# Two of every eight value chunks fetched by GpSimd with an indirect transfer, in a two-layer trunk with expert mixing

## The edit

Of every eight value chunks the third and the seventh (`BY_ROW = (2, 6)`) are no longer loaded by SyncE. GpSimd issues their transfer: an indirect DMA that reads, for each partition, the row of the value table whose number stands in `row_of`, a 128 x 2 tile of row numbers. The row numbers are made once in a layer by two `iota` and stepped by 1024 with a `tensor_scalar` once for every eight chunks after the first eight. The transfer is issued right after GpSimd has finished the chunk two before, so that it lands while the chunk between is split. The same bytes are moved, 64 of the 256 value chunks by the new way.

```diff
+        row_of = at("row_of", [P, 2], work + 53760, U32)
...
+        BY_ROW = (2, 6)
...
                 def load_raw(c, u):
+                    if u in BY_ROW:
+                        return
                     sp.wait_ge(lo_done, VC[l] + c - RAW + 1)
...
             def split_chunk(n):
                 slot, rslot, size = n % SPLIT, n % RAW, CHUNKS[n][3]
-                pool.wait_ge(raw_in[rslot], 16 * (n // RAW + 1))
+                if by_row(n):
+                    pool.wait_ge(rows_in, 16 * rows_before(n + 1))
+                else:
+                    pool.wait_ge(raw_in[rslot], 16 * loads(n))
...
+            def fetch_rows(l, u, done):
+
+                pool.wait_ge(lo_done, done)
+                pool.sem_inc(slot_free, 1)
+                pool.indirect_dma_start(raw[:, (VC[l] + u) % RAW], None, a["v"].rearrange("l c p n -> (l c p) n"),
+                                        bass.IndirectOffsetOnAxis(ap=row_of[:, u // 4:u // 4 + 1], axis=0))\
+                    .then_inc(rows_in, 16)
+
+            def next_rows(l, i):
+
+                pool.wait_ge(rows_next, BODIES * l + i)
+                pool.sem_inc(slot_free, 1)
+                pool.tensor_scalar(row_of[:], row_of[:], float(SPLIT * P), None, ALU.add).then_inc(rows_next, 1)
+                pool.wait_ge(rows_next, BODIES * l + i + 1)
+
-            def split_loop(first, free_sem, free_base, per_body, free_steps, start):
+            def split_loop(first, free_sem, free_base, per_body, free_steps, start, rows=None):
                 with pool.Fori(start, BODIES) as i:
+                    if rows is not None:
+                        next_rows(rows, i)
                     for u in range(SPLIT):
                         n0 = first + u
-                        pool.wait_ge(raw_in[n0 % RAW], 16 * (n0 // RAW + 1) + 16 * (SPLIT // RAW) * i)
+                        if rows is not None and u in BY_ROW:
+                            pool.wait_ge(rows_in, 16 * rows_before(n0 + 1) + 16 * len(BY_ROW) * i)
+                        else:
+                            fewer = sum(v % RAW == u % RAW for v in BY_ROW) if rows is not None else 0
+                            pool.wait_ge(raw_in[n0 % RAW], 16 * loads(n0) + 16 * (SPLIT // RAW - fewer) * i)
...
                         low(n0 + SPLIT * i, n0 % SPLIT, n0 % RAW, 1024)
+                        if rows is not None and u + 2 in BY_ROW:
+                            fetch_rows(rows, u + 2, n0 + 1 + SPLIT * i)
...
+                for k, u in enumerate(BY_ROW):
+                    pool.iota(row_of[:, k:k + 1], [[0, 1]], base=NKEY * NKEY * l + P * u, channel_multiplier=1)\
+                        .then_inc(rows_named, 1)
+                pool.wait_ge(rows_named, 2 * (l + 1))
+                pool.sem_inc(rows_next, 1)
                 for u in range(SPLIT):
                     split_chunk(VC[l] + u)
+                    if u + 2 in BY_ROW:
+                        fetch_rows(l, u + 2, VC[l] + u + 1)
 
                 split_loop(VC[l], v_done, 16 * FIRST_G[l], 32,
-                           [16 * (u // GROUP) - 16 for u in range(SPLIT)], 1)
+                           [16 * (u // GROUP) - 16 for u in range(SPLIT)], 1, rows=l)
```

More of the change, by code:

```diff
@@ L218, in build @@
         y_ready, y_out = sem("y_ready"), sem("y_out")
+        rows_named, rows_next, rows_in = sem("rows_named"), sem("rows_next"), sem("rows_in")
         block = ctx.enter_context(nc.Block())
@@ L276, in wait, with by_row, rows_before, loads @@
                 eng.wait_ge(s, value)
+        def by_row(n):
+            return CHUNKS[n][1] == "v" and CHUNKS[n][2] % SPLIT in BY_ROW
+        def rows_before(n):
+            return sum(by_row(k) for k in range(n))
+        def loads(n):
+            return sum(k % RAW == n % RAW and not by_row(k) for k in range(n + 1))
         def has_taken(eng, m):
```

## The program it belongs to

```python
def peer(h, wq, subkeys, u_tab, v_tab):
    ...
        idx = i1 * N_KEYS + i2            # 8 heads x 16 experts for each token
        gsm = jax.nn.softmax(best, axis=-1)
        ue = u_tab[idx]
        act = jax.nn.gelu(jnp.einsum('td,thkd->thk', xb, ue))
        ve = v_tab[idx]
        return jnp.einsum('thk,thkd->td', (gsm * act).astype(ve.dtype), ve)
```

## The kernel as it stood

| | before |
|---|---|
| time, median of 3 | 5239.62 us |
| profiled execution: span | 5241.2 us |
| PE busy | 4931.4 us (94%) |
| DVE busy | 3760.5 us (72%) |
| POOL busy | 2316.6 us (44%) |
| loads of value chunks, `raw<-in_v` | 256, 512 KB each, 3.8 us from issue to landing (median) |
| the three value matmul lines (L697 to L699) in the chain that ended last | 10% each |

### Profiler output for the unedited kernel

The page is one execution under the profiler, slowest core; times in us unless marked ns, Lnnn a source line. Parts: engine busy times, 40 slices in busy tenths (PEclk is TensorE's granted clock), DMA queues, the critical chain, the costliest instruction groups (busy, mean ns, idle before and its releaser), DMA issues.

```text
span 5241.2 us, 94771 instructions
## 1 busy us (share of the span) xinstructions
PE 4931.4 (94%) x34418; PEld 4750.1 (91%) x34418; DVE 3760.5 (72%) x7844; ACT 1018.1 (19%) x1512; POOL 2316.6 (44%) x1206
## 2 busy tenths in 40 slices
PE   6799999999998999999988899999999989999998
PEld 6768999989988999999986689999899889999998
DVE  6852598888884788888733326988888846666665
ACT  2142101232222111100133321112322221111111
POOL 3403455444333455555531134553344334655553
PEclk9889999999999999999998999999999999999999
DMA  5401233545546555555420112335455464445443
GB/s 201 143 13 61 91 122 113 142 135 156 157 124 197 188 181 181 200 195 180 171 62 28 33 57 95 123 112 146 132 156 154 129 193 150 171 158 176 167 158 109
DMA packets 545565, 715.24 MB, mean 136 GB/s; under 512 B 353793, under 2 KB 355553, under 8 KB 544642
## 3 DMA queue, kind: packets, MB, share of 16 engines
q1 hardware_dynamic: 175248, 533.93, 30.5%
q10 hardware_dynamic: 370034, 177.51, 11.5%
HBM read 540.67 MB, written 170.67 MB: 136 GB/s over the span
## 4 chain that ended last, share of the span: by engine, by line
PE 79%; DVE 12%; issue 4%; DMA 2%; ACT 1%; DVEq 1%; ACTq 1%; SPq 0%
PE acc L438 13%; PE acc L440 13%; PE acc L439 13%; PE acc L697 10%; PE acc L698 10%; PE acc L699 10%; DVE one_b L1402 4%; DVE one_a L1400 3%; PE aux L653 3%; DMA ag<-gate_s 1%; PE aux L496 1%; PE aux L603 1%; PE aux L567 1%; DVEq L1402 1%; PE aux L812 1%
## 5 line engine op out<-in xcount | busy, mean ns | idle before, releaser
L438 PE MATMUL acc<-a_hi,w_hi 128*128 128x320 f32 x5296 | 1690.9, 319 | 54.2 <-DVE a_lo L1182 33.4
L439 PE MATMUL acc<-a_lo,w_hi 128*128 128x320 f32 x5296 | 1656.1, 313 | 0.0
L440 PE MATMUL acc<-a_hi,w_lo 128*128 128x320 f32 x5296 | 1655.9, 313 | 0.0
L384 POOL TENSOR_TENSOR w_lo<-raw,w_hi 128x1024 fp32r<-128x1024 f32 (+1 forms) x601 | 1594.5, 2653 | 48.1
L410 POOL CAST w_hi<-raw 128x1024 fp32r<-128x1024 f32 x496 | 616.2, 1242 | 1999.1 <-PE acc L440 1211.1
L697 PE MATMUL acc<-a_hi,w_hi 128*128 128x320 f32 x4096 | 1276.6, 312 | 35.2 <-DVE a_lo L1423 35.2
L698 PE MATMUL acc<-a_lo,w_hi 128*128 128x320 f32 x4096 | 1269.4, 310 | 0.0
L699 PE MATMUL acc<-a_hi,w_lo 128*128 128x320 f32 x4096 | 1269.3, 310 | 0.0
L438 PEld LDWEIGHTS acc<-a_hi,w_hi 128*128 128x128 f32 x5296 | 1012.8, 191 | 61.1 <-issue 43.0
L439 PEld LDWEIGHTS acc<-a_lo,w_hi 128*128 128x128 f32 x5296 | 1013.4, 191 | 1.7 <-issue 0.5
L440 PEld LDWEIGHTS acc<-a_hi,w_lo 128*128 128x128 f32 x5296 | 1012.2, 191 | 0.0
(11 more groups left out here) (225 smaller groups left out, 3663.9 us busy)
## 6 DMA issues: line engine op xcount, KB each, us to landing
raw<-in_u SPq DMA_DIRECT2D x256, 512.0 KB, 3.6
raw<-in_v SPq DMA_DIRECT2D x256, 512.0 KB, 3.8
gate_s<-gates ACTq DMA_DIRECT2D x80, 1024.0 KB, 10.4
ag<-act_s SPq DMA_DIRECT2D x256, 320.0 KB, 4.0
ag<-gate_s SPq DMA_DIRECT2D x256, 320.0 KB, 4.4
act_s<-a_out ACTq DMA_DIRECT2D x168, 320.0 KB, 2.2
act_s<-tmp ACTq DMA_DIRECT2D x88, 320.0 KB, 3.1
w_mod_v<-in_w_mod SPq DMA_DIRECT2D x48, 512.0 KB, 3.6
```

Source lines behind the costliest of these rows:

```text
L384: pool.tensor_tensor(w_lo[:, slot, 0:size], raw[:, rslot, 0:size], w_hi[:, slot, 0:size].bitcast(F), ALU.subtract).then_inc(lo_done, 1)
L438: pe.matmul(out, wh, hi[:, k, n], start=(k == 0), stop=False)
L439: pe.matmul(out, wh, lo[:, k, n], start=False, stop=False)
L440: return pe.matmul(out, wl, hi[:, k, n], start=False, stop=(k == kt - 1))
```

## Timing with the edit

About level: a run takes 0.41% more time than it did.

The changed kernel took 5260.95 us (median, 5258.56 to 5267.09), the kernel before beside it 5238.72 us: a ratio of 1.0041, with a 95% interval of 1.0028 to 1.0055. It is slower by 22.2 us.

The account below looks back on a forecast made before the run. TensorE was taken as the bound in the second layer's value stage, with nothing reaching it; in the first layer a likely 0 to 4 us gain met about equal cost. Sum about zero: 5240 us, 8 times in 10 between 5222 and 5270 us.

Parts of the forecast that it names:

- The likeliest case: Whole kernel: 5240 us, a change of about zero; within 0.2% had a chance of 0.55.
- GpSimd's spare time: Second layer's value stage: GpSimd's 11.9 us wait per group of four pays for the fetches first; nothing reaches TensorE.
- the estimated 1 to 3 us: Second layer's value stage: estimated cost of a fetch to GpSimd, from its own instructions' length; no profile row priced it.
- a gain was forecast: First layer: two of eight GpSimd waits leave SyncE's queue, so some products' loads may start earlier; likely 0 to 4 us.
- The upper bound of that gain: First layer: at most 17 us, from TensorE's 17.0 us wait on VectorE's low parts.
- The step that failed: First layer: VectorE slows while GpSimd works, so more GpSimd work can cost about as much as the gain.
- The slower rival: First layer: 32 fetches each stretch a VectorE instruction 1.64 us, TensorE waiting: 52 us, 5292 us; slower by over 0.2%: 0.26.

## Afterwards

### Why the prediction was right in its range and wrong in its sum

The main cause of the measured +22.2 us lies in the first layer's value stage, whose loop runs in bodies of eight chunks. In each body VectorE also makes three reductions for the second layer's modulation. The third of them stands on a ring that sets the length of a body: SyncE waits for its result before it loads the next products, VectorE waits for these, TensorE for what VectorE makes of them, and VectorE's additions, with the next reductions behind them, for TensorE. The fetch of the third chunk put 0.81 us of waiting and 1.29 us of issue on GpSimd, and so GpSimd's split of that chunk moved into this reduction, whose first pass then took 2.84 us for 1.21 us (medians). A body grew from 57.75 to 59.55 us (medians); the 15 distances from body to body give 21.4 us.

The cause was shown from both sides. A kernel without any fetch, in which GpSimd only stood still for 3.41 us at that place, took 5262.77 us, 18.9 us more than the kernel before beside it (5243.89 us). With the third chunk's fetch alone, and its split put behind the reduction by a pause, the kernel took 5220.93 us, 24.4 us less than the kernel before beside it (5245.35 us) and as much as with a long pause and no fetch (5220.31 us).

A part of the 21.4 us is TensorE's clock. At the full clock a body grew by 1.4 us, from 57.73 to 59.11 us; seven of the 15 bodies, for two before, held a stretch of 3.4 us at 1.2 GHz and took 60.3 us. TensorE's waits for low parts had grown from 27.1 to 40.2 us in this stage; that they brought the clock down was not shown.

- The range, 5222 to 5270 us, held the measured 5260.95 us by its width. The likeliest case, 5240 us within 0.2%, did not come; slower had a chance of 0.26.
- In the second layer the forecast was that the fetches come out of GpSimd's spare time and nothing reaches TensorE. That was right. TensorE waited 0.0 us there. A fetch took 0.99 us and 0.81 us of waiting before it, together inside the estimated 1 to 3 us, and GpSimd's spare 11.9 us for a group of four shrank to 9.7 us. The transfers landed in 4.3 us (median), where SyncE's loads took 3.7 us. In the first layer this did not hold for the third chunk's: there they landed in 6.5 us.
- In the first layer a gain was forecast, 0 to 4 us from products' loads that start earlier once two of eight waits for GpSimd have left SyncE's queue. It did not come: VectorE's wait for these loads was 42.2 us for 43.8 us. SyncE waited more for VectorE's reductions than for GpSimd, and for neither less than before, when it was 403.9 and 185.0 us (after; waiter, releaser: us, times, longest):

```profile
SPq L386 <- DVE mod L1485: 413.3, 40, 14.1
SPq L354 <- POOL w_lo L399: 195.8, 39, 8.5
```

- The upper bound of that gain, 17 us, was TensorE's wait in 800 us of the stage; the whole stage has 27.1 us. The long pause without a fetch, which also cleared the product and the low part ahead of the third reduction, gained 23.6 us.
- The step that failed is the cost set against this gain: that more GpSimd work in the first layer costs about as much, a few us, which made the sum zero. The stage grew by 24.0 us. The cost was sized by how much work GpSimd adds; what counted was where the work behind it then falls.
- The slower rival was that each fetch stretches a VectorE instruction by 1.64 us and TensorE waits for all of it, 52 us in all. It had the right kind and size: the reduction grew by 1.63 us. But the fetch itself stretched nothing; in the bodies looked at, VectorE's instructions beside it kept their usual 0.81 us (product) and 0.34 us (addition). The displaced split did. And the two fetches of a body did not add: at the full clock a body took 59.00 us with the third chunk's alone, 59.02 us with the seventh's alone and 59.11 us with both, for 57.73 us before. So about half of the 52 us came. That the seventh's, too, costs only by place was not tested.

### What to carry to other kernels

Idle time of an engine is slack against those that wait for it, but not against those whose instructions get longer beside its own: here a VectorE reduction took 2.84 us for 1.21 us beside GpSimd's split. Before anything is put on GpSimd, look at which VectorE instructions its next ones will meet, and whether one of them stands on the chain that closes a loop. A pause of 3.4 us there was worth +0.4% and one of 9.8 us -0.4%, with no work changed. When an off-path engine's change moves the end, a plain pause at the same place, in two lengths, tells cost by place from cost in itself. And compare medians at the same granted clock: the kernels with only one of the two fetches differ by 13 us in time and by 0.02 us in a body at the full clock.

### What the runs showed of the hardware

- GpSimd's semaphore increments are slow in a row: 40 took 3.41 us and 120 took 9.75 us between two chunks, (9.75 - 3.41) / 80 = 0.08 us for each, though each is recorded with 17 ns.
- A VectorE copy of 128x2 took 2.12 us for 0.17 us where it met GpSimd's subtraction for a low part (3.27 us): its small size did not help it.
- An indirect fetch of 128 rows of 4 KB occupied GpSimd for 0.97 us, and for 1.29 us where VectorE's product of two SBUF inputs ran in its first 0.4 us. It landed in 4.3 us (median).
- At the lower clock of 1.2 GHz 15 matmuls of 128x320 fell into 3.4 us, and 25 at 2.4 GHz.
